# Order of row tiles, of projection products and of score banks in the attention steps of a decoder kernel

## What was changed

The order of the row tiles in a head becomes two small, two large, two small, two large. All products of a step (nine as a rule) stand in one portion at its end, instead of three portions of three; what the sample tokens and the turning of values and outputs need comes before it. Weights of large tiles are turned into banks 3 and 5, which the scores of the small tile of that step don't use; the other events keep the ring of banks 6 and 7, in a new order. VectorE reads the rows of the output in the step in which they were made, after the bias of that step. The output of a head is written in two halves. Some tiles moved to other places in SBUF.

```diff
-TILES = (0, 7, 1, 6, 2, 5, 3, 4)
+TILES = (0, 1, 7, 6, 2, 3, 5, 4)
...
+def ahead(g):
+
+    n = filled(g) - filled(g - 1)
+    return n // 2 if g < 0 else 0
+
+
+def beside_scores(g):
+
+    return halves(g) == 2 and g < STEPS - 2
...
+def places():
+
+    banks, turn, used, ring = {}, {}, [0] * 8, 0
+    for e in ring_order():
+        if e[0] == "w" and beside_scores(e[1]):
+            z = 3 + 2 * e[2]
+        else:
+            z, ring = 6 + ring % 2, ring + 1
+        banks[e], turn[e] = z, used[z]
+        used[z] += 1
+    return banks, turn
...
             def open_event(*e):
 
-                if EV[e] >= 2:
-                    pe.wait_ge(ev_free[EV[e] % 2], EV[e] // 2)
+                if TURN[e]:
+                    pe.wait_ge(ev_free[BANK[e]], TURN[e])
                 return bank(e)
...
+                if g >= 4 and g % 4 == 2:
+
+                    wait_weights_read(pe, g - 3)
...
                 scores(g)
-                fill(portion(g))
                 if g >= 2:
                     turn_weights(g - 2)
-                if t == 2:
-                    turn_values(h)
-                fill(portion(g))
+                if g >= 3:
+                    values(g - 3)
                 if t == 0:
                     sample_scores(h)
-                if t == 2:
-                    sample_weights(h)
                 if t == 4:
                     sample_output(h)
                 if t == 5:
                     sample_turn(h)
-                if g >= 3:
-                    values(g - 3)
-                fill(filled(g) - filled(g - 1) - 2 * portion(g))
+                fill(ahead(g))
+                if t == 2:
+                    turn_values(h)
+                    sample_weights(h)
                 if h and t >= 6:
                     turn_output(h - 1, t - 6)
+                fill(filled(g) - filled(g - 1) - ahead(g))
...
-                if g >= 4:
-                    output_rows(g - 4)
                 if t == 1:
                     sample_biased(h)
...
                 biased(g)
+                if g >= 3:
+                    output_rows(g - 3)
                 evac_chunks(chunks_by(g, portion(g)))
```

More of the change, by code:

```diff
@@ L191, in ring_order @@
             order += [("w", g - 2, b) for b in range(halves(g - 2))]
[L192 to L197, removed]
         if g >= 3:
             order.append(("o", g - 3))
+        if g < STEPS and t in (0, 4, 5):
+            order.append((("scores", h), None, None, None, ("output", h), ("turned", h))[t])
+        if g < STEPS and t == 2:
+            order += [("v", h, 0), ("v", h, 1), ("v", h, 2), ("weights", h)]
         if g < STEPS and h and t >= 6:
@@ L204, in ring_order @@
     return order + [("ot", NH - 1, 0), ("ot", NH - 1, 1)]
+def places():
[8 more added lines that the diff above has]
+    return banks, turn
 EV = {e: n for n, e in enumerate(ring_order())}
+BANK, TURN = places()
 def program(nc, I, O, S):
@@ L267, in program @@
         Z = [sb(f"line{i}", [P, LINEW]) for i in range(7)]
+        sb("behind_lines", [P, 192])
         c0 = top[0]
@@ L271, in program @@
         XCL = sb("xc_lo", [P, T], F32R)
+        c1 = top[0]
+        QP = sb("q_padded", [P, 272])
         f0 = top[0]
@@ L300, in program @@
         xr, yr = region(b0, a0), region(a0, n0)
-        zr, cr, fr = region(l0, c0), region(c0, f0), region(f0, top[0])
+        zr, cr, fr = region(l0, c0), region(c0, c1), region(f0, top[0])
         RQ = at("roots_by_quarter", [P, QT + TS], F32, l0 + 3 * 4 * LINEW)
@@ L309, in program @@
         VC = xr("v_pages", [P, NB * NPG, P])
+        KS = xr("k_sample", [P, TS])
         RAW = [yr(f"raw{p}", [P, T]) for p in range(2)]
         V = [yr(f"v{p}", [P, KT, P]) for p in range(2)]
-        PR0 = [zr(f"probs0_{p}", [P, 512 + 512 * (p % 2)]) for p in range(4)]
-        PR1 = [zr(f"probs1_{p}", [P, 512 + 512 * p]) for p in range(2)]
+        VS = yr("v_sample", [P, P])
+        PR0 = [zr(f"probs0_{p}", [P, 512 + 512 * (p // 2)]) for p in range(4)]
+        PR1 = [zr(f"probs1_{p}", [P, SEQ]) for p in range(2)]
         PR = (PR0, PR1)
-        WTS = [zr(f"w_t{p}", [P, 512 + 512 * p]) for p in range(2)]
-        OTB = zr("o_t_head", [P, SEQ])
-        SPR = zr("sample_probs", [P, SCOLS])
+        WTS = [zr(f"w_t{p}", [P, SEQ]) for p in range(2)]
         JUNK = zr("square_out", [P, P])
+        OTB = [zr("o_t_head0", [P, 512]), cr("o_t_head1", [P, 512])]
+        SPR = cr("sample_probs", [P, SCOLS])
         BIAS = cr("bias_strip", [P, 2, SEQ])
@@ L324, in program @@
         SMK = cr("sample_mask", [P, TS + 2])
-        QP = cr("q_padded", [P, 272])
-        KS = cr("k_sample", [P, TS])
-        VS = cr("v_sample", [P, P])
         OQ = fr("o_q", [P, 2, 8, P])
@@ L385, in program @@
         kv_out = [sem("kv_out0"), sem("kv_out1")]
-        ev_done, ev_free = sem("ev_done"), [sem("ev_free0"), sem("ev_free1")]
+        ev_done, ev_free = sem("ev_done"), {z: sem(f"ev_free{z}") for z in (3, 5, 6, 7)}
         bias_in = [sem("bias_in0"), sem("bias_in1")]
@@ L456, in bank @@
         def bank(e):
-            return 6 + EV[e] % 2
+            return BANK[e]
         def wait_event(eng, *e):
@@ L463, in wait_event_read @@
         def wait_event_read(eng, *e):
-            eng.wait_ge(ev_free[EV[e] % 2], EV[e] // 2 + 1)
+            eng.wait_ge(ev_free[BANK[e]], TURN[e] + 1)
         def wait_weights_read(eng, g):
@@ L603, in _ @@
             for h in range(NH - 2):
-                sp.wait_ge(o_out, 16 * (h + 1))
+                sp.wait_ge(o_out, 32 * (h + 1))
                 sp.dma_start(XNL[:, h, 0:SEQ].bitcast(F32), S["o"][:, h, :]).then_inc(o_back[h], 16)
@@ L1425, in values_out @@
                                    PS[:, bank(("v", h, half)), :], ACT.Copy
-                                   ).then_inc(ev_free[EV["v", h, half] % 2], 1)
+                                   ).then_inc(ev_free[BANK["v", h, half]], 1)
                 wait_event(act, "v", h, 2)
@@ L1430, in values_out @@
                 act.activation(VS[0:TS, :], PS[0:TS, bank(("v", h, 2)), 0:P], ACT.Copy
-                               ).then_inc(ev_free[EV["v", h, 2] % 2], 1)
+                               ).then_inc(ev_free[BANK["v", h, 2]], 1)
             def weights_back(g):
@@ L1442, in weights_back @@
                     act.activation(WTS[g % 2][:, lo:hi], PS[:, bank(e), 0:hi - lo], ACT.Copy
-                                   ).then_inc(ev_free[EV[e] % 2], 1)
+                                   ).then_inc(ev_free[BANK[e]], 1)
             def exponentials(g):
@@ L1471, in output_back @@
                 if h and half == 0:
-                    act.wait_ge(o_out, 16 * h)
+                    act.wait_ge(o_out, 32 * h)
                 wait_event(act, *e)
[L1474 to L1479, removed]
+                act.activation(OTB[half][:, :], PS[:, bank(e), :], ACT.Copy,
+                               scale=SUBG[:, :]).then_inc(ev_free[BANK[e]], 1)
+                wait_event_read(act, *e)
+                act.dma_start(S["o"][:, h, 512 * half:512 * (half + 1)], OTB[half][:, :]
+                              ).then_inc(o_out, 16)
             def output_high(h, half):
@@ L1514, in sample_back @@
                 act.activation(SOUT[:, :, :].rearrange("p b e -> p (b e)"), PS[:, bank(e), 0:SBB * P],
-                               ACT.Copy).then_inc(ev_free[EV[e] % 2], 1)
+                               ACT.Copy).then_inc(ev_free[BANK[e]], 1)
             def high_o(h):
@@ L1567, in _ @@
                            PS[:, bank(("squares",)), 0:NH * TS], ACT.Sqrt,
-                           scale=1.0 / P, bias=EPSC[:, :]).then_inc(ev_free[EV["squares",] % 2], 1)
+                           scale=1.0 / P, bias=EPSC[:, :]).then_inc(ev_free[BANK["squares",]], 1)
             weights_back(STEPS - 2)
@@ L2035, in output_rows @@
                     wait_event(dve, "ot", h - 2, 1)
-                e = EV["o", g]
-                dve.tensor_copy(OQ[:, h % 2, i, :], PS[:, 6 + e % 2, 0:P]).then_inc(ev_free[e % 2], 1)
+                z = BANK["o", g]
+                dve.tensor_copy(OQ[:, h % 2, i, :], PS[:, z, 0:P]).then_inc(ev_free[z], 1)
             def biased(g):
@@ L2098, in sample_biased @@
             def sample_biased(h):
-                e = EV["scores", h]
+                z = BANK["scores", h]
                 wait_event(dve, "scores", h)
@@ L2105, in sample_biased @@
                 dve.memset(CARRY[:, 3:4], 0.0)
-                dve.tensor_tensor_reduce(SPR[:, :], PS[:, 6 + e % 2, 0:SCOLS], SBI[:, 0:SCOLS],
+                dve.tensor_tensor_reduce(SPR[:, :], PS[:, z, 0:SCOLS], SBI[:, 0:SCOLS],
                                          1.0, 3e38, ADD, ALU.min, SST[:, 0:1]
-                                         ).then_inc(ev_free[e % 2], 1)
+                                         ).then_inc(ev_free[z], 1)
             def sample_normalized(h):
@@ L2117, in sample_combined @@
             def sample_combined(h):
-                e = EV["weights", h]
```

(17 more changed lines are left out.)

## What the kernel has to compute

```python
s = jnp.einsum('bqhcd,bkhcd->bhcqk', q, k).astype(jnp.float32) * ATTN_SCALE
s = jnp.where((rel >= 0)[None, None, None], s + bias[None, :, None], NEG_INF)
p = jax.nn.softmax(jnp.concatenate(scores, axis=-1), axis=-1)
w = p[:, :, 0] - lam * p[:, :, 1]
out = out + jnp.einsum('bhqk,bkhe->bqhe', w[..., off:off + n].astype(v.dtype), v)
...
o = rmsnorm(o, subln) * (1.0 - lam_init)
return o.reshape(bsz, t_len, D_V) @ w_o
```

## Where the time went without the edit

| | before |
|---|---|
| time, median of three | 2666.09 us |
| profiled execution | 2666.05 us |
| its span | 2664.2 us |
| TensorE matmul busy | 2601.3 us (98%) |
| VectorE busy | 1424.0 us (53%) |
| ScalarE busy | 691.8 us (26%) |
| GpSimd busy | 827.6 us (31%) |
| first and last projection product of the change's kind | 1211.0 and 1659.0 us |
| granted TensorE clock, 1260 to 1620 us | 1.00 |

### One profiled run, no edit

The page is one execution under the profiler, slowest core; times in us unless marked ns, Lnnn a source line. Parts: engine busy times, 40 slices in busy tenths (PEclk is TensorE's granted clock), DMA queues, the critical chain, the costliest instruction groups (busy, mean ns, idle before and its releaser), DMA issues.

```text
span 2664.2 us, 40177 instructions
## 1 busy us (share of the span) xinstructions
PE 2601.3 (98%) x16872; PEld 2539.9 (95%) x16872; DVE 1424.0 (53%) x2242; ACT 691.8 (26%) x1150; POOL 827.6 (31%) x458
## 2 busy tenths in 40 slices
PE   8899999999999999999999999899999999999996
PEld 8899999999999999998999988799999999999996
DVE  7766375544444444576555555536445544444446
ACT  5455131111111111123444444512111111111112
POOL 2332333233323323343333333023233323323331
PEclk9899999999999999999999999999999999999998
DMA  4111311111111111133233323311111111111112
GB/s 147 36 42 39 114 48 41 48 48 43 46 48 48 41 48 48 48 130 114 91 92 97 98 94 101 121 55 40 48 48 46 42 48 48 40 48 48 47 42 80
DMA packets 79042, 170.05 MB, mean 64 GB/s; under 512 B 9445, under 2 KB 44773, under 8 KB 78606
## 3 DMA queue, kind: packets, MB, share of 16 engines
q1 hardware_dynamic: 73774, 145.18, 17.2%
q10 hardware_dynamic: 5088, 22.30, 2.2%
HBM read 145.93 MB, written 26.23 MB: 65 GB/s over the span
## 4 chain that ended last, share of the span: by engine, by line
PE 92%; DVE 4%; ACT 1%; issue 1%; POOL 1%; DMA 0%; DVEq 0%; ACTq 0%; SPq 0%; POOLq 0%
PE psum L743 74%; PE psum L912 4%; PE psum L916 3%; PE psum L914 3%; PE psum L965 3%; PE psum L941 2%; PE psum L953 1%; DVE line L1650 1%; PE psum L1024 0%; POOL w_lo L646 0%; DVE xn_lo L1667 0%; DVE y L1800 0%; DVE y L2234 0%; DVE line L1787 0%; PE psum L997 0%
## 5 line engine op out<-in xcount | busy, mean ns | idle before, releaser
L743 PE MATMUL psum<-xn_hi,w_hi 128*128 128x352 f32 x3072 | 667.0, 325 | 15.9 <-DVE w_lo L1689 9.9
L743 PE MATMUL psum<-xn_lo,w_hi 128*128 128x352 f32 x3072 | 662.5, 323 | 0.0
L743 PE MATMUL psum<-xn_hi,w_lo 128*128 128x352 f32 x3072 | 662.0, 324 | 0.0
L642 POOL TENSOR_SCALAR w_hi<-w_raw 128x1024 fp32r<-128x1024 f32 x174 | 192.4, 1106 | 1466.6 <-PE psum L743 1392.5
L743 PEld LDWEIGHTS psum<-xn_hi,w_hi 128*128 128x128 f32 x3072 | 523.7, 189 | 19.5 <-issue 12.5
L743 PEld LDWEIGHTS psum<-xn_lo,w_hi 128*128 128x128 f32 x3072 | 527.8, 188 | 0.0
L743 PEld LDWEIGHTS psum<-xn_hi,w_lo 128*128 128x128 f32 x3072 | 522.5, 188 | 0.0
L646 POOL TENSOR_TENSOR w_lo<-w_raw,w_hi 128x1024 fp32r<-128x1024 f32 x174 | 449.3, 2582 | 14.5
L1674 DVE TENSOR_TENSOR x<-psum,x 128x1056 f32<-128x1056 f32 x208 | 261.4, 1257 | 265.4 <-PE psum L743 261.4
L1345 ACT ACTIVATE line<-line,columns 128x1072 f32<-128x1072 f32 x96 | 123.3, 1285 | 1057.3 <-DVE line L1633 1057.3
L1628 DVE TENSOR_TENSOR line<-psum,inverse_rms 128x704 f32<-128x704 f32 x102 | 91.0, 892 | 462.4 <-PE psum L743 462.2
(11 more groups left out here) (246 smaller groups left out, 2605.1 us busy)
## 6 DMA issues: line engine op xcount, KB each, us to landing
w_raw<-in_w SPq DMA_DIRECT2D x200, 512.0 KB, 3.5
k_pages<-in_cache_k SPq DMA_DIRECT2D x128, 64.0 KB, 2.2
v_pages<-in_cache_v SPq DMA_DIRECT2D x128, 64.0 KB, 2.0
scratch_line<-scratch_row ACTq DMA_DIRECT2D x1, 4608.0 KB, 21.9
x<-in_x SPq DMA_DIRECT2D x8, 528.0 KB, 8.7
scratch_x<-x ACTq DMA_DIRECT2D x1, 4224.0 KB, 12.8
out_k<-raw ACTq DMA_DIRECT2D x8, 528.0 KB, 2.7
out_v<-raw ACTq DMA_DIRECT2D x8, 528.0 KB, 3.2
```

Source lines behind the costliest of these rows:

```text
L642: pool.tensor_scalar(WHI[:, s], WRAW[:, s], 1.0, 0.0, ALU.mult, ALU.add).then_inc(w_hi, 1)
L743: last = pe.matmul(PS[:, 3 * (a % 2) + c, 0:CH], w[:, s, k, :], r[:, c * CH:(c + 1) * CH], start=start and first, stop=stop and final)
```

## A guess before measuring

TensorE was taken to set the pace where the change acts, VectorE and ScalarE having slack. The sum was 2666 - 11 + 17 = 2672 us, called 2671 because the gain may be larger; range 2658 to 2682 us.

## Measured

New time over old: 1.0068, so slower.

The changed kernel took 2683.55 us (median of four executions, 2682.73 to 2684.1), the kernel before 2666.03 us (2664.92 to 2666.22): 1.0068 times the time, 95% interval 1.0055 to 1.0081. It is slower by 17.5 us, and 2683.55 lies just above the top of the forecast range.

The account below looks back on a forecast made before the run.

Parts of the forecast that it names:

- The direction: Whole kernel: slower was given a chance of 0.47, faster 0.27 and same 0.26.
- the stand itself: Step 2 of each head: TensorE stands some 2.9 us awaiting normalized sample probabilities, 2.5 us more, 17 us in seven heads.
- the 0.4 us of stand: Step 2, kernel before: TensorE was taken to stand 0.4 us there, when products stood between.
- the gain of the portions that go: About 59 steps: two of three product portions go, with the passage from scores to products; 11 us saved, 9 to 17 possible.
- The slow starts: Start of each product portion: first matmul takes 0.25 to 0.26 us instead of 0.16 to 0.17; 10.6 us saved in all.
- The slow passage out of the scores: From scores to products: this passage goes too, perhaps for one slow start of the same cost, 0.09 us.
- The rival: Turns between small fp32 work and products cost more: gain 17 us or more, step 2 stand 1.5 us, 2658 us; no chance given.

## Afterwards

### Why the prediction was wrong

The forecast was 2671 us, 2658 to 2682; the measured time is 2683.55 us, against 2666.03 before. The main cause of the slower time is the stand (idle time) of TensorE in step 2 of each head, and the lower clock that came with it. With three or six of the nine products put back ahead of the turned values in that step, and nothing else changed, the kernel took 2665.8 and 2665.9 us: all of the loss hangs on it.

- The direction, and the stand itself, were forecast rightly: TensorE would wait in step 2 for the sample probabilities, which VectorE makes behind two bias passes of the largest tile, 2.5 us more a head than before, 17 us in seven heads. Measured: 1.04 + 1.05 us of idle time in six heads and 2.34 us in the first, 14.9 us. That the sizes lie so near is in part luck. From the end of the scores to the transposed probabilities 4.7 us pass, where 4.5 were forecast, but TensorE had 2.65 us of work in that time and not 1.5, so the stand is 2.1 us and not 2.9; and the 0.4 us of stand that the forecast took off for the kernel before is not there, as that kernel shows no wait of TensorE from 1260 to 1620 us. The second half of the turned values also had to wait for the output rows, inside the same stand.
- The step that failed: "I count 11 us, and call 9 to 17 possible" as the gain of the portions that go, as if nothing were given back. The slow starts themselves were sized well: products fell from 37.53 to 35.89 us a head, 1.64 us, 11.5 us in seven. But the turned weights, which now stand directly behind the scores, rose by 1.0 us a head and the values by 0.8 us, while outputs and sample parts gained 0.5. About 0.3 us of the 1.64 is left in a head, and some 2.5 us in all seven (the 14.9 us of idle time less the 12.4 us that the heads lost apart from the falls of the clock). The slow passage out of the scores stayed: it moved from the products to the turned weights (eight blocks took 0.79 us before and 0.93 after). With one portion alone, on the kernel before, three blocks behind the scores took 0.38 us instead of 0.25, with no wait among them. Of the 0.8 us of the values, 0.4 is in step 7, where the part rose from 0.58 to 1.00 us with a wait of 0.17 us for a ring bank behind it; the rest I read from the rows and did not isolate.
- The term that was missing: the clock, put at nothing. In five heads the granted clock went from 1.00 to 0.50, and products started 0.29 us apart instead of 0.16 for about 3 us. From scores to scores, heads with a fall took 65.4 to 65.5 us against 63.9 without, so five cost about 7.8 us. Neither this nor the 8.5 us of gain that did not come would alone have taken 2671 us past 2682; together they do.
- The rival, a gain of 17 us with a stand of only 1.5 us, did not come: the gain was about 2.5 us, the stand 2.1 us.
- A gain that was not forecast came at the end of attention. From the first product of the output projection to the first product of the stage behind attention the kernel before took 49.4 us and the changed one 45.9 us; TensorE's idle time there fell from 6.0 to 4.0 us. The three variants with the new tile order and banks took 45.8 us, the one with a single portion on the old order 47.7 us. So it goes with the new order, banks and portions; no run separates them.

The sum by measurement: stands of 14.9 us less the 2.5 that are left of the gain are 12.4, falls of the clock 7.8, the stretch ahead of the first scores 1.4, the end of attention -3.6: 18.0 us, the difference of the spans. The 1.4 are no clear effect of the change: with one portion alone, whose program up to there is that of the kernel before, the first scores came 1.9 us later than in it.

One part alone would have misled: with the products in one portion (step 2 left as it was) but the old banks and tile order, the kernel took 2686.24 us, because the values, and the turned sample output, directly behind the turned weights of a large tile wait for ScalarE to free one of two banks (14.2 and 4.1 us of waits). The score banks and the new order remove that, 3.0 us a head in the turned weights, and with the stand cured as well the three parts together end where they began.

### What to carry to other kernels

Filler work between dependent parts does two things: it costs a slow start for each portion (0.09 us here), which is easy to see, and it covers a wait, which is seen only once it is gone. Before moving it, list for each part behind it which engine must finish what, and leave filler there: three products, 1.5 us, in one step of eight were worth 17.7 us here. When a new wait is priced on TensorE, price the clock behind it too, by the granted clock of the next few microseconds.

### What the runs showed that I had not expected

- Idle time far shorter than the step can come with a fall of the clock: two waits of 1.04 and 1.05 us with five short transposes between them came with a clock of 0.50 in four heads of six, and not in the other two, though the rows ahead look alike. A single wait of 2.34 us, in the first head, did so too, and one of 3.10 us in six heads of six. With waits of 0.25 and 0.45 us or less, and one of 0.90 us, the clock stayed at 1.00. Only transposes ran between the waits; no run here separates their share from that of the idle time.
- Freeing a bank earlier made the kernel 12 us slower (VectorE read the output rows ahead of the bias in step 2): the engine that frees the bank runs its program in order and had to wait for the producer first, which gave a stand of 3.10 us instead of 1.04 + 1.05 and a lower clock in all seven heads.
- Matmul busy time hid all of this: TensorE was 98% busy before and 97% after, and 97% of the span is no measure of what the starts cost.
